# One logarithm instruction over 2048 elements in place of two over 1024, in the attention stage of an eight-core decoder trunk

## The chip, the cores and the metric

The kernel runs on the eight cores of one Trainium2 chip. Each core computes one of the eight sequences of the batch, from input to output, with no traffic between the cores. The metric is the device time of the slowest core in microseconds (us). The engines of a core work in parallel, each with its own instruction stream in a fixed order: TensorE (PE in the profile, its weight loads PEld), VectorE (DVE), ScalarE (ACT), GpSimd (POOL, which here only issues weight transfers) and SyncE (SP, transfers of inputs and outputs). They meet at semaphores, each of which counts finished instructions.

## The reference

Two layers. Each has a half-step SwiGLU, then a token mixer, then a half-step SwiGLU; the mixer is stick-breaking attention in layer 0 and a gated linear recurrence (RG-LRU) in layer 1. The width is 1024, the sequence 2048 tokens, and attention has 16 heads of 64. Only the attention is touched here:

```python
for blk in range(S // Q_BLOCK):
    z = jnp.einsum('bhqd,bhkd->bhqk', q[:, :, t0:L], k[:, :, :L])     # q already scaled by 1/8
    mask = s_idx[None, :] < t_idx[:, None]
    log_keep = jnp.where(mask, jax.nn.log_sigmoid(-z), 0.0)
    later = lax.cumsum(log_keep, axis=3, reverse=True) - log_keep
    w = jnp.where(mask, jnp.exp(jax.nn.log_sigmoid(z) + later), 0.0)
    outs.append(jnp.einsum('bhqk,bhkd->bhqd', w, v[:, :, :L]))
```

With e = exp(z), log_sigmoid(-z) is -ln(1 + e). A weight is e times the exponential of minus the sum of ln(1 + e) over the key itself and all later keys. So each score needs an exponential and a logarithm on ScalarE, and the sum over keys is made by TensorE.

## The kernel before, in words

Activations lie transposed, features on the partitions and tokens along the row. Eight SwiGLU runs (`RUNS`) follow one another; `attention()` stands ahead of the run (0, 1, 0), that is behind the two runs (one per half of the tokens) of the first SwiGLU. All engines' orders are written out by the program when it is built.

The attention has 160 steps (`STEPS`). A step is one pair of heads (`hg`, `hp`), one chunk of 512 queries (`qc`) and one group of 256 keys (`kp`), walked from the latest keys to the earliest. The 256 keys are split by parity into two sets of 128, called `par` 0 and 1; within a step `par` 0 and 1 hold the two keys of each neighbouring pair. A tile of one parity is 128 keys by 2 heads by 512 queries, so 1024 elements per partition. The first step of each chunk touches the diagonal and uses only 256 of the 512 query columns (`first_col` gives 256), so its tiles have 512 elements. There are 32 such first steps, 32 last steps (kp = 0, the end of a chunk), and 96 between them, called middle steps here: for each of eight head pairs 0, 2, 4 and 6. Each of the 128 steps that are not first ones is full, with 512 columns.

What one step i does, and in which order each engine has it:

- ScalarE, function `attention` from line 952: `e_op(i, par)` takes exp of the scores in PSUM (`pairs[0]`) into `e_sb[i % 3]` (the third buffer shares its bytes with the tile `gelu`, and shows under that name); `sp_op(i, par)` takes ln(1 + e) from there into `sp_sb[par]` in bf16 (line 966); `E_op(i)` takes exp of the running sums in PSUM (`pairs[1]`) into `E_sb`, which shows as `nrm`. The order is: e(i+1, 0), E(i), e(i+1, 1), sp(i+1, 0), sp(i+1, 1), and again. All of them are recorded at line 840.
- TensorE, function `attention` from line 736 on, all recorded at line 591: for each parity it waits for `sp_set` and adds the sum over this step's keys to the running sums (`r_mm(i, negUI, par, "local")`, two matmuls of 512 columns, one per head); then `o_mm(i - 1)`, four matmuls of the weights of the step before with the values; `z_mm(i + 1, 1)`, the scores of the next step's second parity; `side(2 * i)`; a wait for `E_set` of step i; then the rest of the sums, again two matmuls per parity (`r_mm(i, negLs, par, "rest")`), which completes the running sums for the steps to come; `z_mm(i + 2, 0)`; and `side(2 * i + 1)`. In a last step `r_zero` clears the sums in place of the rest.
- `side(...)` holds jobs that `side_plan` lays between the attention's matmuls by their costs and due times: projections of queries and keys (`q`, `k`: four matmuls of 512 columns in each half), of values (`v`: eight of 256), of the output (`wo`: four of 512), and modulation vectors (`mod`: sixteen of one column). Their weights come through a ring of three slots that POOL fills. By that plan 22 of the 96 middle steps have nothing or only a `mod` job or two in `side(2 * i)`, and 74 have matmuls of a projection there.
- VectorE, from line 1199: `odd_op(i)` (line 1204) multiplies e of parity 1 by 1 + e of parity 0, in place, and so waits for `sp_set` of parity 1; `w_op(i)` (line 1215) multiplies e by `E_sb` into the weights; and it moves the results of side jobs out of PSUM.

The single tile of each `sp_sb[par]` is reused every step: `sp_op(i, par)` waits until the rest (in a last step the local part) of step i - 1 has read it, each parity for its own matmuls. The event `sp_set` is counted once per parity, and so is `r_mm`.

Of the kernel before, what the change touches and what calls it, by code (L numbers as in the profile page):

```python
# [7 lines left out]
BF16 = mybir.dt.bfloat16  # L8
# [499 lines left out]
def build_once(known):  # L508
# [41 lines left out]
    def scratch(*tiles):  # L550
        with contextlib.ExitStack() as stack:
            return [stack.enter_context(nc.sbuf_tensor(n, list(shape), dt)) for n, shape, dt in tiles]
# [9 lines left out]
    lru_w = {"xb": wxb, "gate": wgate}  # L562
    _, onT0, onT1 = scratch(("run_bytes2", *run_bytes[1:]), ("onT0", [128, KD, 512], F32), ("onT1", [128, KD, 512], F32))
    onT = [onT0, onT1]
    qT, kT, vv0, vv1, oT, e0, e1, sp0, sp1 = scratch(
        ("qT", [128, 2, S], BF16), ("kT", [128, 2, S], BF16), ("vv0", [128, NB, 256], BF16), ("vv1", [128, NB, 256], BF16),
        ("oT", [128, 4, S], BF16), ("e_sb0", [128, 2, 2, 512], F32), ("e_sb1", [128, 2, 2, 512], F32),
        ("sp_sb0", [128, 2, 512], BF16), ("sp_sb1", [128, 2, 512], BF16))
    vv, sp_sb = [vv0, vv1], [sp0, sp1]

    e_sb = [e0, e1, gelu[:, :, :].rearrange("p a (b c) -> p a b c", c=512)]
    E_sb = nrm[:, 0:2, :]
# [14 lines left out]
    def tensor_engine(h):  # L587
        q = Line(h)

        def mm(out, lhsT, rhs, first, final, skip=False):  # L590
            return h.matmul(out, lhsT=lhsT, rhs=rhs, start=first, stop=final, skip_group_check=skip)  # L591
# [148 lines left out]
        def attention():  # L740
            def z_mm(i, par):
                hg, hp, qc, kp = STEPS[i]
                c = first_col(qc, kp)
                if par == 0:
                    q.wait_ge(sig["qkv_set"], ("q", hg, hp, qc))
                    q.wait_ge(sig["qkv_set"], ("k", hg, hp, kp // 2))
                    if i > 0:
                        q.wait_ge(sig["e_set"], (i - 1, 1))
                else:
                    q.wait_ge(sig["e_set"], (i, 0))  # L750
                masked = kp >= 2 * qc
                for s in range(2):
                    pr = slice(64 * s, 64 * s + 64)
                    ins = mm(banks[s][:, c:512], kT[pr, hp, kp * 256 + par * 128:kp * 256 + par * 128 + 128],
                             qT[pr, hp, qc * 512 + c:qc * 512 + 512], True, not masked, skip=masked)
                if masked:
                    for s in range(2):
                        ins = mm(banks[s][:, c:c + 256], ident, masks[par], False, True, skip=True)
                ins.then_inc(sig["z_mm"].sem, sig["z_mm"].mark((i, par)))

            def r_mm(i, m, par, part):
                hg, hp, qc, kp = STEPS[i]
                c = first_col(qc, kp)
                for s in range(2):
                    ins = mm(banks[2 + s][:, c:512], m, sp_sb[par][:, s, c:512], False, True, skip=True)
                ins.then_inc(sig["r_mm"].sem, sig["r_mm"].mark((i, part, par)))

            def r_zero():
                for s in range(2):
                    mm(banks[2 + s], zeros_bf[:, :], hT[:, 0, 0:512], True, True)  # L770

            def o_mm(i):
                hg, hp, qc, kp = STEPS[i]
                c = first_col(qc, kp)
                if i == FIRST[hg, hp, qc]:
                    if i > 0:
                        q.wait_ge(sig["o_set"], STEPS[i - 1][:3])
                    else:
                        q.wait_ge(sig["inv_set"], (0, 1, NT - 1))
                    mm(banks[7], zeros_bf[:, :], hT[:, 0, 0:512], True, True)  # L780
                q.wait_ge(sig["w_set"], i)
                for par in range(2):
                    q.wait_ge(sig["qkv_set"], ("v", hg, 2 * kp + par))
                    for s in range(2):
                        ins = mm(banks[7][64 * s:64 * s + 64, c:512], vv[hg % 2][:, 2 * kp + par, hp * 128 + s * 64:hp * 128 + s * 64 + 64],
                                 w_sb[:, par, s, c:512], False, True, skip=True)
                ins.then_inc(sig["o_mm"].sem, sig["o_mm"].mark(i))

            last = len(STEPS) - 1
            q.wait_ge(sig["zeros_set"], 0)  # L790
            side(-2)
            q.wait_ge(sig[RING_AT_ATTENTION[7][0]], RING_AT_ATTENTION[7][1])
            norm_sum(banks[7], 0, 1, NT - 1)
            side(-1)
            r_zero()
            z_mm(0, 0)
            z_mm(0, 1)
            z_mm(1, 0)
            for i in range(last + 1):
                for par in range(2):  # L800
                    q.wait_ge(sig["sp_set"], (i, par))
                    r_mm(i, negUI, par, "local")
                if i > 0:
                    o_mm(i - 1)
                if i + 1 <= last:
                    z_mm(i + 1, 1)
                side(2 * i)
                q.wait_ge(sig["E_set"], i)
                if i != LAST[STEPS[i][:3]]:
                    for par in range(2):  # L810
                        r_mm(i, negLs, par, "rest")
                elif i < last:
                    r_zero()
                if i + 2 <= last:
                    z_mm(i + 2, 0)
                side(2 * i + 1)
            o_mm(last)
            wait_unit(("wo", 1))
            wo = wview(("wo", 1), 0, 4, D)
            q.wait_ge(sig["E_set"], last)  # L820
            q.wait_ge(sig["o_set"], (3, 1, NT - 1))
            for o in range(KD):
                if o >= 4:
                    q.wait_ge(sig["x_set"], ("wo", 1, o - 4, NT - 1))
                for k in range(4):
                    ins = mm(banks[o % 4], wo[:, k, o * 128:(o + 1) * 128], oT[:, k, cols(NT - 1)], k == 0, k == 3)
                ins.then_inc(sig["wo_mm"].sem, sig["wo_mm"].mark(("wo", 1, o, NT - 1)))
# [8 lines left out]
    def scalar_engine(h):  # L836
        q = Line(h)

        def act(out, in_, func, name, key, **kw):
            h.activation(out=out, in_=in_, func=func, **kw).then_inc(sig[name].sem, sig[name].mark(key))  # L840
# [112 lines left out]
        def attention():  # L953
            def e_op(i, par):
                c = first_col(*STEPS[i][2:])
                q.wait_ge(sig["z_mm"], (i, par))
                if i >= 3:
                    q.wait_ge(sig["w_set"], i - 3)
                act(e_sb[i % 3][:, par, :, c:512], pairs[0][:, :, c:512], AF.Exp, "e_set", (i, par), scale=0.125)

            def sp_op(i, par):
                c = first_col(*STEPS[i][2:])
                q.wait_ge(sig["e_set"], (i, par))
                if i >= 1:
                    q.wait_ge(sig["r_mm"], (i - 1, "local" if i - 1 == LAST[STEPS[i - 1][:3]] else "rest", par))
                act(sp_sb[par][:, :, c:512], e_sb[i % 3][:, par, :, c:512], AF.Ln, "sp_set", (i, par), bias=1.0, scale=1.0)

            def E_op(i):
                c = first_col(*STEPS[i][2:])
                q.wait_ge(sig["r_mm"], (i, "local", 1))  # L970
                if i >= 1:
                    q.wait_ge(sig["w_set"], i - 1)
                act(E_sb[:, :, c:512], pairs[1][:, :, c:512], AF.Exp, "E_set", i)

            for k in range(KD):
                shifted(0, 1, 2, k)
            for part in range(4):
                square(0, 1, 3, part)
            inv_root(banks[7], 0, 1, 3)
            for k in range(KD):  # L980
                shifted(0, 1, 3, k)
            e_op(0, 0)
            e_op(0, 1)
            sp_op(0, 0)
            sp_op(0, 1)
            for i in range(len(STEPS)):
                if i + 1 < len(STEPS):
                    e_op(i + 1, 0)
                E_op(i)
                if i + 1 < len(STEPS):  # L990
                    e_op(i + 1, 1)
                    sp_op(i + 1, 0)
                    sp_op(i + 1, 1)
            q.wait_ge(sig["w_set"], len(STEPS) - 1)

        q.wait_ge(sig["consts_in"], 0)
# [12 lines left out]
    def vector_engine(h):  # L1009
# [190 lines left out]
        def attention():  # L1200
            def odd_op(i):
                c = first_col(*STEPS[i][2:])
                q.wait_ge(sig["sp_set"], (i, 1))
                done(h.scalar_tensor_tensor(out=e_sb[i % 3][:, 1, :, c:512], in0=e_sb[i % 3][:, 0, :, c:512], scalar=1.0,  # L1204
                                            in1=e_sb[i % 3][:, 1, :, c:512], op0=ALU.add, op1=ALU.mult), "odd_set", i)

# [132 lines left out]
```

## Time and profile before

The median of three runs is 3145.74 us (3142.35 to 3380.93). The profiled execution took 3144.51 us; the span of its slowest core is 3142.9 us from first to last instruction, so 1.6 us lie around it.

| engine | busy us on the page of core 4, the slowest | share of the span |
|---|---|---|
| PE (TensorE matmul) | 2889.8 | 92% |
| DVE (VectorE) | 1569.7 | 50% |
| ACT (ScalarE) | 1529.5 | 49% |
| POOL (GpSimd) | 271.1 | 9% |

The first logarithm of the attention starts at 587.9 us and the last step's at 1408.7 us; the stage takes 826 us, from 586 to 1412, about a quarter of the span. Busy time is the sum over instructions of one engine; neighbouring matmuls overlap in the records, so that PE's busy time is not its share of peak. In an idle column the name after `<-` is what ended the wait.

### The profile page before, as it was taken

The numbers are of one execution on the slowest core, as the hardware profiler recorded it, in microseconds if no ns is written. First come the engines' busy times: TensorE is split into PE (matmuls) and PEld (weight loads), VectorE is DVE, ScalarE is ACT, GpSimd is POOL, SyncE is SP. The second block draws the span as 40 slices with busy tenths as digits, with TensorE's granted clock in tenths as the row PEclk, the third lists the DMA queues.
The fourth block names the chain that finished last, engine by engine and source line by source line (L and its number), as shares of the span: only waits on it lengthen the run. The fifth ranks groups of instructions, "written<-read, shape, count | busy, mean of one in ns | idle before, by whom it ended". The sixth has DMA issues, their size and how long they took to land.

```text
span 3142.5 us, 42565 instructions; the slowest of 8 cores (3125.2 to 3142.9 us)
## 1 busy us (share of the span) xinstructions
PE 2912.8 (93%) x14928; PEld 1279.9 (41%) x14928; DVE 1569.0 (50%) x1808; ACT 1529.0 (49%) x1891; POOL 270.6 (9%) x315
## 2 busy tenths in 40 slices
PE   2999999899898998888999999999999999999998
PEld 1444444334343343333444444444444444444443
DVE  1323323577677876784324224224556546556323
ACT  3411311689888887885214114115574565655112
POOL 1110110000000000000101101101100001000110
PEclk8999999999999999999999999999999999999999
DMA  9686665142532032313555555755545455435754
GB/s 204 85 110 84 81 87 74 14 61 35 74 55 34 14 48 41 54 28 44 77 73 71 79 74 75 95 74 68 74 68 73 55 74 74 68 53 80 116 75 87
DMA packets 324620, 220.85 MB, mean 70 GB/s; under 512 B 24128, under 2 KB 314048, under 8 KB 324416
## 3 DMA queue, kind: packets, MB, share of 16 engines
q0 software_dynamic: 315888, 201.22, 47.5%
q1 hardware_dynamic: 8528, 16.93, 1.7%
q8 instruction: 127, 2.08, 0.3%
q14 instruction: 77, 0.63, 0.1%
HBM read 410.93 MB, written 8.39 MB: 133 GB/s over the span
## 4 chain that ended last, share of the span: by engine, by line
PE 82%; ACT 6%; DMA 5%; issue 4%; DVE 3%; POOL 0%; DVEq 0%; ACTq 0%; POOLq 0%
PE bank L591 82%; DMA wslot<-ffn_w_gu 2%; ACT sp_sb L840 2%; DMA wslot<-mod_w 1%; ACT hT L840 1%; DVE nrm L1057 1%; DMA wslot<-sb_w_qkv 1%; ACT nrm L840 1%; ACT L840 1%; DVE xT L1062 1%; ACT e_sb L840 1%; ACT gelu L840 1%; DMA wslot<-sb_w_o 1%; ACT sg L840 0%; DVE nrm L1215 0%
## 5 line engine op out<-in xcount | busy, mean ns | idle before, releaser
L591 PE MATMUL bank<-hT,wslot 128*128 128x512 bf16 x6144 | 1370.0, 381 | 42.6 <-DMA wslot<-ffn_w_gu 23.7
L591 PEld LDWEIGHTS bank<-hT,wslot 128*128 128x128 bf16 x6144 | 597.0, 98 | 770.3 <-issue 82.1
L840 ACT ACTIVATE sg<-bank 128x512 f32<-128x512 f32 x352 | 208.6, 595 | 951.2 <-PE bank L591 950.6
L1160 DVE TENSOR_TENSOR actT<-bank,sg 128x512 bf16<-128x512 f32 x352 | 242.1, 690 | 854.6 <-PE bank L591 649.7
L591 PE MATMUL bank<-actT,wslot 128*128 128x512 bf16 x2816 | 619.2, 380 | 0.9 <-ACT ra L840 0.9
L1062 DVE SCALAR_TENSOR_TENSOR xT<-bank,gsc,xT 128x512 f32<-128x512 f32 x512 | 379.4, 748 | 338.4 <-PE bank L591 334.9
L591 PEld LDWEIGHTS bank<-actT,wslot 128*128 128x128 bf16 x2816 | 275.7, 98 | 335.1 <-issue 6.6
L591 PE MATMUL bank<-sp_sb,cbf 128*128 128x512 bf16 (+1 forms) x1152 | 292.9, 360 | 45.6 <-ACT sp_sb L840 35.0
L1215 DVE TENSOR_TENSOR nrm<-e_sb,nrm 128x2048 bf16<-128x2048 f32 (+1 forms) x107 | 223.7, 2091 | 58.5 <-ACT nrm L840 56.1
L840 ACT ACT_TABLE_LOAD x126 | 161.7, 1283 | 180.6 <-PE bank L591 159.5
L1278 POOL DMA_DIRECT2D wslot<-ffn_w_gu x176 | 153.9, 879 | 1063.5 <-PE bank L591 1063.5
L840 ACT ACTIVATE e_sb<-bank 128x1024 f32<-128x1024 f32 (+1 forms) x214 | 200.2, 935 | 31.9 <-PE bank L591 31.5
L840 ACT ACTIVATE sp_sb<-e_sb 128x1024 bf16<-128x1024 f32 (+1 forms) x214 | 197.0, 969 | 36.9 <-PE bank L591 36.4
L840 ACT ACTIVATE nrm<-bank 128x1024 f32<-128x1024 f32 (+1 forms) x188 | 166.8, 887 | 31.5 <-PE bank L591 27.9
L840 ACT ACTIVATE hT<-nrm,sm 128x512 bf16<-128x512 f32 x192 | 132.4, 721 | 83.6 <-DVE nrm L1057 83.3
L591 PEld LDWEIGHTS bank<-sp_sb,cbf 128*128 128x128 bf16 x1152 | 100.1, 98 | 177.7 <-issue 117.4
L840 ACT ACTIVATE gelu<-xT 128x1024 bf16<-128x1024 f32 x112 | 115.1, 1048 | 99.0 <-DVE xT L1062 57.1
L1204 DVE SCALAR_TENSOR_TENSOR e_sb<-e_sb 128x1024 f32<-128x1024 f32 (+1 forms) x107 | 120.2, 1123 | 71.7 <-ACT sp_sb L840 70.5
L1057 DVE SCALAR_TENSOR_TENSOR nrm<-xT,Asc,nrm 128x512 f32<-128x512 f32 x192 | 135.4, 746 | 37.0 <-ACT nrm L840 25.7
L591 PE MATMUL bank<-qT,kT 64*128 64x512 bf16 (+1 forms) x640 | 119.6, 369 | 15.2 <-ACT e_sb L840 10.9
L840 ACT ACTIVATE gelu<-bank 128x1024 f32<-128x1024 f32 (+1 forms) x146 | 119.2, 829 | 10.2 <-PE bank L591 9.8
L1215 DVE TENSOR_TENSOR nrm<-gelu,nrm 128x2048 bf16<-128x2048 f32 (+1 forms) x53 | 108.6, 2048 | 26.5 <-ACT nrm L840 25.4
(73 smaller groups left out, 1767.9 us busy)
## 6 DMA issues: line engine op xcount, KB each, us to landing
wslot<-ffn_w_gu POOLq DMA_DIRECT2D x176, 512.0 KB, 7.6
wslot<-mod_w POOLq DMA_DIRECT2D x36, 1024.0 KB, 8.4
wslot<-ffn_w_down POOLq DMA_DIRECT2D x32, 1024.0 KB, 8.5
wslot<-ffn_w_down POOLq DMA_DIRECT2D x16, 768.0 KB, 7.3
xT<-x SPq DMA_DIRECT2D x4, 2048.0 KB, 18.3
out<-onT SPq DMA_DIRECT2D x8, 1024.0 KB, 5.0
wxb<-lru_w_in POOLq DMA_DIRECT2D x10, 512.0 KB, 6.5
wgate<-lru_w_in POOLq DMA_DIRECT2D x10, 512.0 KB, 7.2
```

The source lines that it names most:

```text
L591: return h.matmul(out, lhsT=lhsT, rhs=rhs, start=first, stop=final, skip_group_check=skip)
L840: h.activation(out=out, in_=in_, func=func, **kw).then_inc(sig[name].sem, sig[name].mark(key))
L1057: done(h.scalar_tensor_tensor(out=ntmp[k % 2][:], in0=xT[:, k, cols(t)], scalar=Asc[l][:, sub * KD + k:sub * KD + k + 1], in1=inv[i % 2][: ...
L1062: done(h.scalar_tensor_tensor(out=xT[:, o, cols(t)], in0=banks[b][:], scalar=gsc[l][:, sub * KD + o:sub * KD + o + 1], in1=xT[:, o, cols(t ...
L1160: done(h.tensor_tensor(out=actT[:, 2 * pu + cc, cols(t)], in0=banks[2 + n % 2][:], in1=sgs[n % 2][:], op=ALU.mult), "act_set", (*run, n))
L1204: done(h.scalar_tensor_tensor(out=e_sb[i % 3][:, 1, :, c:512], in0=e_sb[i % 3][:, 0, :, c:512], scalar=1.0, in1=e_sb[i % 3][:, 1, :, c:512 ...
L1215: done(h.tensor_tensor(out=w_sb[:, :, :, c:512], in0=e_sb[i % 3][:, :, :, c:512], in1=E_sb[:, :, c:512].unsqueeze(1).broadcast_to([128, 2, ...
L1278: h.dma_start(out=dst, in_=src).then_inc(s_in.sem, s_in.mark(unit, 16))
```

## The change

`sp_sb0` and `sp_sb1` become one tile `sp_sb` of [128, 2, 2, 512] with the parity as a dimension. `sp_op(i)` takes both parities in one ScalarE instruction, 2048 elements per partition in a full step and 1024 in a first one. It counts `sp_set` once. It waits for the exp of parity 1 and for the reading matmuls of parity 1 of the step before, which come after those of parity 0 on their engines. TensorE waits once for `sp_set` ahead of the local sums of both parities, and VectorE's `odd_op` waits for the same event. No matmul, no exponential and no transfer is added, removed or moved in its engine's order.

```diff
-        ("sp_sb0", [128, 2, 512], BF16), ("sp_sb1", [128, 2, 512], BF16))
-    vv, sp_sb = [vv0, vv1], [sp0, sp1]
+        ("sp_sb", [128, 2, 2, 512], BF16))
+    vv = [vv0, vv1]
...
-                    ins = mm(banks[2 + s][:, c:512], m, sp_sb[par][:, s, c:512], False, True, skip=True)
+                    ins = mm(banks[2 + s][:, c:512], m, sp_sb[:, par, s, c:512], False, True, skip=True)
...
             for i in range(last + 1):
+                q.wait_ge(sig["sp_set"], i)
                 for par in range(2):
-                    q.wait_ge(sig["sp_set"], (i, par))
                     r_mm(i, negUI, par, "local")
...
-            def sp_op(i, par):
+            def sp_op(i):
                 c = first_col(*STEPS[i][2:])
-                q.wait_ge(sig["e_set"], (i, par))
+                q.wait_ge(sig["e_set"], (i, 1))
                 if i >= 1:
-                    q.wait_ge(sig["r_mm"], (i - 1, "local" if i - 1 == LAST[STEPS[i - 1][:3]] else "rest", par))
-                act(sp_sb[par][:, :, c:512], e_sb[i % 3][:, par, :, c:512], AF.Ln, "sp_set", (i, par), bias=1.0, scale=1.0)
+                    q.wait_ge(sig["r_mm"], (i - 1, "local" if i - 1 == LAST[STEPS[i - 1][:3]] else "rest", 1))
+                act(sp_sb[:, :, :, c:512], e_sb[i % 3][:, :, :, c:512], AF.Ln, "sp_set", i, bias=1.0, scale=1.0)
...
                 if i + 1 < len(STEPS):
                     e_op(i + 1, 1)
-                    sp_op(i + 1, 0)
-                    sp_op(i + 1, 1)
+                    sp_op(i + 1)
...
             def odd_op(i):
-                q.wait_ge(sig["sp_set"], (i, 1))
+                q.wait_ge(sig["sp_set"], i)
```

## Rows read from the trace of the kernel before

**Rows 1.** The page: ScalarE's busy tenths in 40 slices of the span.

```profile
ACT  3411311699888887885214114115573655655112
```

**Rows 2.** Busy time by engine over the attention stage, with its granted clock.

```profile
core 4: us, PE busy (x) PEld busy (x) DVE busy (x) ACT busy (x) POOL busy (x), PEclk, DMA share, GB/s
586.00:1412.00 826.00, 728.70 (x4592) 299.99 (x4676) 615.16 (x541) 708.25 (x800) 39.20 (x45) 0.98 0.29 42
```

**Rows 3.** Waits in the attention stage: total us, times, longest us.

```profile
ACT sp_sb L840 <- PE bank L591: 55.7, 75, 10.5
PE bank L591 <- ACT sp_sb L840: 38.2, 83, 1.0
...
PE bank L591 <- DMA wslot<-sb_w_qkv: 8.2, 5, 4.5
PE bank L591 <- DMA wslot<-sb_w_o: 7.9, 2, 4.7
PE bank L591 <- DMA wslot<-mod_w: 7.3, 2, 4.4
```

**Rows 4.** One middle step with projection work: start, length, engine, operation, idle before.

```profile
706.90 2.00 ACT L840 ACTIVATE sp_sb<-e_sb 128x1024 bf16<-128x1024 f32 x2 [0.30 <-PE bank L591]
...
709.02 0.13 PEld L591 LDWEIGHTS bank<-sp_sb,cbf 128*128 128x128 bf16 x2 [0.54 <-issue]
709.57 0.62 PE L591 MATMUL bank<-nrm,vv 128*64 128x512 bf16 x4
709.79 1.02 ACT L840 ACTIVATE nrm<-bank 128x1024 f32<-128x1024 f32 x1
...
710.45 1.05 PE L591 MATMUL bank<-wslot,hT 128*128 128x256 bf16 x8
711.33 1.03 PE L591 MATMUL bank<-sp_sb,cbf 128*128 128x512 bf16 x3
...
712.02 2.00 ACT L840 ACTIVATE sp_sb<-e_sb 128x1024 bf16<-128x1024 f32 x2 [0.29 <-remote]
712.29 0.10 PEld L591 LDWEIGHTS bank<-qT,kT 64*128 64x128 bf16 x2 [0.42 <-issue]
```

**Rows 5.** Logarithms in the attention stage by shape: busy us, mean ns, idle before.

```profile
L840 ACT ACTIVATE sp_sb<-e_sb 128x1024 bf16<-128x1024 f32 x174 | 174.3, 1049 | 38.4 <-PE bank L591 36.2 <-remote 1.7
...
L840 ACT ACTIVATE sp_sb<-e_sb 128x512 bf16<-128x512 f32 x40 | 22.8, 622 | 0.0
```

**Rows 6.** A middle step that has only a mod job in its first side slot.

```profile
780.28 1.02 ACT L840 ACTIVATE nrm<-bank 128x1024 f32<-128x1024 f32 x1
...
781.42 0.56 PEld L591 LDWEIGHTS bank<-sp_sb,cbf 128*128 128x128 bf16 x4
...
782.14 2.00 ACT L840 ACTIVATE sp_sb<-e_sb 128x1024 bf16<-128x1024 f32 x2
```

**Rows 7.** A last step and the first step after it.

```profile
714.14 0.13 PEld L591 LDWEIGHTS bank<-sp_sb,cbf 128*128 128x128 bf16 x2 [0.43 <-issue]
...
714.92 1.02 ACT L840 ACTIVATE nrm<-bank 128x1024 f32<-128x1024 f32 x1 [0.40 <-PE bank L591]
...
720.42 1.02 ACT L840 ACTIVATE e_sb<-bank 128x1024 f32<-128x1024 f32 x1 [0.55 <-PE bank L591]
...
721.34 1.05 ACT L840 ACTIVATE sp_sb<-e_sb 128x1024 bf16<-128x1024 f32 x1
```

**Rows 8.** A ScalarE instruction that waits for the one before it on its own engine.

```profile
570.62 0.58 ACT L840 ACTIVATE bank<-bank 128x512 f32<-128x512 f32 x1 [2.42 <-PE bank L591]
571.29 0.60 ACT L840 ACTIVATE nrm<-bank 128x512 f32<-128x512 f32 x1
```

**Rows 9.** TensorE at a wait for a weight transfer.

```profile
814.36 0.57 PE L591 MATMUL bank<-cact,wslot 128*128 128x1 bf16 x16 [4.43 <-DMA wslot<-mod_w]
```

**Rows 10.** Busy time and granted clock of an undisturbed stretch and behind that wait.

```profile
776.00:812.00 36.00, 31.07 (x223) 13.06 (x224) 27.53 (x23) 30.88 (x37) 3.28 (x4) 1.00 0.34 51
814.30:820.00 5.70, 5.40 (x45) 2.32 (x48) 1.30 (x2) 2.67 (x4) 0.88 (x1) 0.50 0.99 93
```

More of the change, by code:

```diff
@@ L564, in build_once @@
     onT = [onT0, onT1]
-    qT, kT, vv0, vv1, oT, e0, e1, sp0, sp1 = scratch(
+    qT, kT, vv0, vv1, oT, e0, e1, sp_sb = scratch(
         ("qT", [128, 2, S], BF16), ("kT", [128, 2, S], BF16), ("vv0", [128, NB, 256], BF16), ("vv1", [128, NB, 256], BF16),
         ("oT", [128, 4, S], BF16), ("e_sb0", [128, 2, 2, 512], F32), ("e_sb1", [128, 2, 2, 512], F32),
-        ("sp_sb0", [128, 2, 512], BF16), ("sp_sb1", [128, 2, 512], BF16))
-    vv, sp_sb = [vv0, vv1], [sp0, sp1]
+        ("sp_sb", [128, 2, 2, 512], BF16))
+    vv = [vv0, vv1]
     e_sb = [e0, e1, gelu[:, :, :].rearrange("p a (b c) -> p a b c", c=512)]
@@ L983, in attention @@
             e_op(0, 1)
-            sp_op(0, 0)
-            sp_op(0, 1)
+            sp_op(0)
             for i in range(len(STEPS)):
```

## The prediction

> **What bounds the kernel now.** First the page's slices, to find the stage: ScalarE is at 8 or 9 tenths only between about 586 and 1412 us, where attention runs [rows 1]. Then the stage by itself: of 826 us TensorE is busy 728.7 and ScalarE 708.3, at a granted clock of 0.98 [rows 2]. Neither is full. Then the waits, to see how the missing 12 to 14% arise: the two engines wait for each other over the logarithm. ScalarE stands idle ahead of a logarithm 75 times, 55.7 us in all, until a matmul is done, and TensorE 83 times, 38.2 us, until a logarithm is done [rows 3]. So a ring of dependences sets the pace, and one step shows it.
>
> Logarithms of neighbouring middle steps start at 706.90 and 712.02, a period of 5.12 us [rows 4]. Followed from one start to the next: two logarithms, 2.00, end at 708.90; the weight load of the second parity's local sums starts at 709.02, 0.12 later; its two matmuls take until the next group starts at 709.57, which is 0.55; `o_mm`, `z_mm` and the first side slot run on TensorE from there to 711.33, 1.76; then the rest sums begin, and 0.69 later, when the first parity's two are through, the next logarithm starts. The sum is 2.00 + 0.12 + 0.55 + 1.76 + 0.69 = 5.12: the whole period, with nothing left over. In it the logarithm of parity 0 is long used by TensorE while that of parity 1 runs, and the rest matmuls of parity 1 run beside the first logarithm. These two overlaps are what the change touches. A second ring runs over the exponential of the sums: E starts at 709.79, 0.77 after that weight load [rows 4].
>
> 22 of the 96 middle steps have little in the first side slot. There the same chain is shorter than ScalarE's own five instructions, the logarithm follows the exponential without idle time [rows 6], and the period is 4.75 us by ScalarE alone (0.95 for each of five instructions, the spacing at which two logarithms of 1.049 make 2.00 [rows 4, 5]).
>
> **ScalarE's saving.** A logarithm of 512 elements takes 622 ns and one of 1024 takes 1049 [rows 5]; the difference, 427 per 512 elements, makes 1049 + 854 = 1903 ns for 2048. That goes against 2.00 us for the pair [rows 4], so 0.10 us is saved per full step. No instruction of 2048 elements stands in ScalarE's trace, so I bound it: with no fixed cost left it would be 4 x 427 = 1.71 (a gain of 0.29), with the whole of both kept 2 x 1049 = 2.10 (a loss of 0.10). I take 1.90, as the line through the two lengths gives it. In a first step the 1024 elements take 1.05 in place of 1.14 [rows 5], hidden in most.
>
> **TensorE's wait for the logarithm.** With one event, both parities' local sums start after the whole logarithm. Two matmuls cost 0.55 with the change of weights at the end and four cost 0.96 (711.33 to 712.29) [rows 4], so two more cost 0.41; from the columns alone it is near 0.43, and I take 0.42. Behind them, in TensorE's order, stand `o_mm`, `z_mm` and the side slot, so all of them move by 0.42, and E(i) on ScalarE, which needs the last local matmul, moves too. What covered this work until now was the run time of the second logarithm, and that cover is gone.
>
> **ScalarE's wait for the rest.** The logarithm now overwrites both halves of one tile and must wait for the rest sums of parity 1, two matmuls later: another 0.42. The exp(i+1, 1), for which it waits too, is no bound in a middle step: E ends 1.02 after its start, the exponential starts some 0.95 behind E's start and is done about 3.4 us after the end of the logarithm, while the rest needs 3.9.
>
> **A middle step then.** With projection work in the slot: 1.90 + 0.12 + 0.97 + 1.76 + 1.11 = 5.86, against 5.12: +0.74. With little in the slot TensorE reaches the rest sums before E is done. E starts 0.12 + 0.77 + 0.42 = 1.31 after the logarithm's end and ends at 2.33; the weight load of the rest followed E's end of 781.30 by 0.12 [rows 6], the first matmul some 0.03 later, and the rest takes 0.69 + 0.42 = 1.11 to release the logarithm. The period is 1.90 + 2.33 + 0.15 + 1.11 = 5.49 against 4.75, again +0.74. So the two kinds come out alike, and 96 x 0.74 = 71 us.
>
> **Last and first steps.** Between the logarithm of a last step at 712.02 [rows 4] and that of the full step two further on, at 721.34 [rows 7], lie 9.32 us. After the last step E already waits for the local sums (0.40 idle, and it starts 0.78 after their weight load at 714.14) [rows 7]. TensorE's order runs without a pause from there to the exponential at 720.42, which waits for it, so this moves by 0.42. At the end comes a new wait of ScalarE for itself: the logarithm followed the exponential 0.92 after its start (720.42 to 721.34) by overlapping it [rows 7], and now it needs the exponential finished. An instruction that needs the one before it started 0.09 after that one's end (570.62 + 0.58 to 571.29) [rows 8], so 1.02 + 0.09 - 0.92 = +0.19. With 0.10 saved the pair of steps gets +0.51. Where the first step has projection work in its own slot, or TensorE waits for its logarithm, half-width rest and local pairs (0.21 each) come on top; the dearest of these get +0.85. Over 31 pairs I take 0.6: 19 us.
>
> **VectorE** gets its odd product at the same event as before, the end of the second half, and its weights still depend on E. They are ready 2.33 + 0.24 + 2.29 = 4.9 us after the logarithm's end, and `o_mm` of the next step asks for them after 5.9 + 1.1: no cost. **Weight transfers** lose nothing; nine waits of TensorE for them, 8.2 + 7.9 + 7.3 = 23.4 us in all [rows 3], shrink where a slower TensorE reaches the weights later, by at most about 0.5 each: -4 us.
>
> **Sum.** 71 + 19 - 4 = +86 us on an execution of 3144.5 us (span 3142.9 and 1.6 around it), 3230.5; the median of the runs shown, 3145.7, lies 1.2 above that execution, which is less than the sum's own error. I predict **3230 us**, 2.7% slower. The bounds of the merged logarithm (-0.19 to +0.20 a step on 160 steps) give this case its own range, 3200 to 3262.
>
> A rule would have it otherwise. ScalarE's instructions follow each other at 0.95 us for 1024 elements, of which 854 ns are the elements and about 0.1 is fixed [rows 4, 5]. "ScalarE: Activation LUTs" of the Trainium skill, section "Rules for kernel authors", has a budget of about 0.3 us for each ACTIVATE beside the elements (with its bias as a pointer), by which 160 saved instructions would be an estimate of 48 us gained; its section "What ACT_TABLE_LOAD costs" adds that back-to-back instructions overlap by about 93 ns, with which the spacing here agrees.
>
> **Rivals.** *Not slower: ScalarE sets the pace.* If the chain through TensorE had slack wherever the cuts fall (light slots, E hidden behind an exponential), only the saving would stay: 160 x 0.10 = 16 us, 3129. For it speaks ScalarE's 4.75 us period in the light steps [rows 6]; against it the 75 waits ahead of a logarithm [rows 3] and that 5.12 is filled by the chain. It decides from the point at which both delayed pairs of matmuls fit in idle time, which for 74 middle steps is zero. Chance 0.08. The skill's budget named above is on this rival's side.
>
> *Only one pair counts.* If the wait for the rest of parity 1 is hidden, say behind the exponential, a middle step gets 0.42 - 0.10 = 0.32, 96 of them 31 us, and pairs of last and first steps some 9: 3144.5 + 40 = 3184. Against it: the rest sums were already last ahead of the logarithm, by 0.29 and 0.30 us of idle time [rows 4]. Chance 0.15.
>
> *The clock falls too.* TensorE's idle time grows to about 1.1 us in one piece each step. Its longest wait for a logarithm now is 1.0 us [rows 3], and a stretch full of such steps keeps a granted clock of 1.00; behind a wait of 4.43 us [rows 9] the clock is 0.50, the lower level of 1.2 GHz [rows 10]. At that level TensorE's terms of a step, 0.97 + 1.76 + about 0.8, would double, +3.5 us; if it befell one middle step in four, 24 x 3.5 = 84 us more: 3314. The idle piece is nearer to 1.0 than to 4.4. Chance 0.12. "Perfetto Trace Analysis" of the Trainium skill, section "Matmul Optimizations", asks for matmuls back to back in batches because the engine scales its power with use; that is this rival.
>
> **The numbers.** The forecast has 0.60, and 0.05 is left for what I don't see. The range is **3180 to 3275**: it holds the forecast with its bounds and the one-pair case, and leaves out the gain (0.08) and most of the clock case. No change can be told from the measurement within about 2%, which is 3083 to 3209. Faster by over 2% would need 0.4 us per step, which nothing offers: 0.02. Slower by over 2%: most of the forecast (0.55), the clock case and a little of the rest: 0.69. Within 2%: 0.29.
>
> **What would show it.** In the profile after: one logarithm of 1.90 us per full step; logarithms of middle steps 5.86 and 5.49 us apart; four local matmuls together behind the logarithm, with TensorE idle about 1.1 us ahead of them; idle time of ScalarE ahead of E (0.4) and ahead of the logarithm (0.6); a stage of some 912 us; nothing changed outside it; a granted clock near 0.98. I am wrong if ScalarE has no idle time ahead of the logarithm, if the merged instruction is far from 1.90, or if the clock of the stage falls.

## The result and the profile after

The changed kernel is slower. Over the runs taken with the kernel before, the ratio is 1.0332, 95% interval 1.0296 to 1.0369; a second comparison on another occasion gave 1.0303, interval 1.0260 to 1.0346. On the 3144.5 us execution that the prediction summed on, these are +104 and +95 us, against +86 predicted. Executions in which one die shows a much lower granted clock, two of the four of before in the first comparison among them, are left out of the ratios. The others of that comparison took 3142.4 and 3145.7 us before and 3239.4, 3248.2 and 3267.2 us after.

The profiled execution took 3267.2 us with a span of 3265.7, which is 122.8 us above before. Three pieces add up to it, read from the start of the first and of the last logarithm of the stage. The first starts at 609.75 us in place of 587.93: +21.8, in the part ahead of attention, which the change does not touch. From the first to the last logarithm it is 924.5 us in place of 820.7: +103.8. The part behind is 2.8 us shorter. The windows of the two kernels over 100 to 300 us, far ahead of attention, show what the first piece is; before stands first:

```profile
100.00:300.00 200.00, 190.34 (x994) 88.34 (x1012) 60.98 (x93) 43.51 (x64) 23.18 (x27) 0.97 0.70 95
```

```profile
100.00:300.00 200.00, 193.47 (x888) 84.11 (x904) 56.51 (x86) 39.32 (x57) 21.88 (x25) 0.83 0.74 88
```

The third column from the right is the granted clock, 0.97 and 0.83. So 22 us of this one execution are a clock that fell ahead of the change, on this core and its neighbour, core 3; in the second profile of the same kernel (below) the first logarithm starts at 581.7 and the span is 3234.7. The stage is what the change moved. One middle step of it, in the timeline of the changed kernel (start, length, engine, line, operation, idle time before):

```profile
711.19 1.91 ACT L840 ACTIVATE sp_sb<-e_sb 128x2048 bf16<-128x2048 f32 x1 [0.71 <-PE bank L591]
...
713.21 0.56 PEld L591 LDWEIGHTS bank<-sp_sb,cbf 128*128 128x128 bf16 x4 [1.32 <-issue]
713.24 1.02 PE L591 MATMUL bank<-sp_sb,cbf 128*128 128x512 bf16 x4 [0.86 <-ACT sp_sb L840]
714.19 0.14 PEld L591 LDWEIGHTS bank<-nrm,vv 128*64 128x64 bf16 x4 [0.42 <-issue]
...
714.42 1.02 ACT L840 ACTIVATE nrm<-bank 128x1024 f32<-128x1024 f32 x1 [0.41 <-PE bank L591]
...
715.95 1.03 PE L591 MATMUL bank<-sp_sb,cbf 128*128 128x512 bf16 x4
...
717.07 1.91 ACT L840 ACTIVATE sp_sb<-e_sb 128x2048 bf16<-128x2048 f32 x1 [0.71 <-PE bank L591]
```

From 711.19 to 717.07 the period is 5.88 us, where [rows 4] had 5.12. The ring can be followed as before: the logarithm 1.91; 0.11 to the weight load of the local sums; 0.98 for four matmuls, which stand together now with TensorE idle for 0.86 ahead of them; 1.76 to the rest sums at 715.95; and 1.12 from there to the next logarithm. Both new idle pieces of ScalarE are in the rows: 0.41 ahead of E and 0.71 ahead of the logarithm. A light middle step runs from 699.78 to 705.30, and a last step and a first step from 717.07 over 722.03 to 726.95:

```profile
699.78 1.91 ACT L840 ACTIVATE sp_sb<-e_sb 128x2048 bf16<-128x2048 f32 x1 [0.71 <-PE bank L591]
...
705.30 1.91 ACT L840 ACTIVATE sp_sb<-gelu 128x2048 bf16<-128x2048 f32 x1 [0.35 <-PE bank L591]
...
722.03 1.06 ACT L840 ACTIVATE sp_sb<-gelu 128x1024 bf16<-128x1024 f32 x1
...
725.78 1.02 ACT L840 ACTIVATE e_sb<-bank 128x1024 f32<-128x1024 f32 x1 [0.55 <-PE bank L591]
...
726.95 1.91 ACT L840 ACTIVATE sp_sb<-e_sb 128x2048 bf16<-128x2048 f32 x1
```

That is 5.52 us (before 4.75) and 4.96 + 4.92 = 9.88 us for the pair (before 9.32 in [rows 4, 7]). The waits of the stage, 609 to 1537 us, show the same as totals; they answer to [rows 3]:

```profile
PE bank L591 <- ACT sp_sb L840: 141.9, 127, 2.0
...
ACT sp_sb L840 <- PE bank L591: 106.5, 111, 10.1
...
ACT nrm L840 <- PE bank L591: 81.5, 149, 2.9
...
PE bank L591 <- DMA wslot<-mod_w: 10.9, 2, 7.9
PE bank L591 <- DMA wslot<-sb_w_qkv: 9.1, 3, 4.1
...
PE bank L591 <- DMA wslot<-sb_w_o: 5.4, 2, 4.3
```

TensorE waits for a logarithm 127 times (there are 128 full steps), 141.9 us in place of 38.2; ScalarE waits for the matmuls ahead of a logarithm for 106.5 in place of 55.7. The waits for weights are 25.4 us in place of 23.4 on this core; as a mean over the eight cores they are 18.9 in place of 21.7, and 17.6 in the second profile. And the logarithms by shape, which answer to [rows 5]:

```profile
L840 ACT ACTIVATE sp_sb<-e_sb 128x2048 bf16<-128x2048 f32 x87 | 166.2, 1910 | 74.0 <-PE bank L591 72.3
```

### The profile page after: what moved, and what is told of

Same layout as the page of the kernel before. It is cut to its first block, busy times and chain, and to the rows that moved or that the text cites. A ratio compares the mean times of both kernels' runs of the same rounds, so it can differ in the third digit from the quotient of the medians.

```text
span 3265.7 us, 41673 instructions; the slowest of 8 cores (3219.4 to 3265.7 us)
## 1 busy us (share of the span) xinstructions
PE 2916.7 (89%) x14644; PEld 1289.8 (39%) x14928; DVE 1570.4 (48%) x1808; ACT 1523.7 (47%) x1731; POOL 270.6 (8%) x315
## 4 chain that ended last, share of the span: by engine, by line
PE 76%; ACT 12%; DMA 5%; issue 4%; DVE 3%; POOL 0%; DVEq 0%; ACTq 0%; POOLq 0%
PE bank L591 76%; ACT sp_sb L840 7%; DMA wslot<-ffn_w_gu 2%; DMA wslot<-mod_w 1%; DVE nrm L1055 1%; ACT hT L840 1%; ACT L840 1%; DVE xT L1060 1%; DMA wslot<-sb_w_qkv 1%; ACT nrm L840 1%; ACT gelu L840 1%; DMA wslot<-sb_w_o 1%; ACT e_sb L840 1%; ACT sg L840 0%; ACT ra L840 0%
## 5 line engine op out<-in xcount | busy, mean ns | idle before, releaser
L591 PE MATMUL bank<-actT,wslot 128*128 128x512 bf16 x2760 | 628.1, 386 | 4.4 <-ACT ra L840 0.9
L591 PE MATMUL bank<-sp_sb,cbf 128*128 128x512 bf16 (+1 forms) x1106 | 268.2, 361 | 149.6 <-ACT sp_sb L840 141.9
L840 ACT ACTIVATE sp_sb<-e_sb 128x2048 bf16<-128x2048 f32 (+1 forms) x107 | 187.3, 1751 | 75.9 <-PE bank L591 72.3
```

## The experiments

Theory: the ring through TensorE is lengthened by two pairs of matmuls, 0.42 us each, one per moved wait, less 0.10 us that the longer instruction saves. Rivals: only one of the two waits counts; the long instruction itself costs; and the surplus over the clean step sums is lost clock, or weight waits. A clean step is one with a granted clock of 1.00 and no weight wait in it or just ahead of it. Three of the ratios below (1.0114, 1.0105 and 0.9921) are differences of under 2%, and the interval of each leaves out 1.

### The changed kernel once more

> The changed kernel again, beside the kernel before on the same chip. Theory (a ring of dependences through TensorE, lengthened by two pairs of matmuls, 0.42 us each, less 0.10 us of ScalarE): 5.88 us between logarithms of middle steps with projection work and 5.52 in light ones, ratio 1.030 to 1.034. If part of the 1.033 measured first came from the first SwiGLU, where two cores of that profile ran at a lower clock before attention began, this run's attention stage is as long (some 918 us between the first and the last logarithm) but the ratio is nearer to 1.030.

Ratio 1.0303 (1.0260 to 1.0346). On its slowest core the stage has 920.9 us between the first and the last logarithm, and on the eight cores 913 to 921, where before has 817 to 822. As means over the cores the stage costs 100 us in the first profile (913 to 926 us) and 96 in the second. The part ahead of attention is not longer here: the first logarithm starts at 581.7 on that core.

### The two waits apart, and together with two logarithms

> Kernel before with two logarithms as they were; only TensorE waits for the second before the local sums of either parity. Theory: 0.42 us per step, middle steps 5.12 to 5.54 and light ones 4.75 to 5.17, last steps 4.42 to 4.84; 128 full steps x 0.42 = 54 us, ratio 1.017. Rival (only the wait for the rest counts, this one is hidden): middle steps stay at 5.12, ratio 1.000.

```diff
             for i in range(last + 1):
+                q.wait_ge(sig["sp_set"], (i, 1))
                 for par in range(2):
-                    q.wait_ge(sig["sp_set"], (i, par))
                     r_mm(i, negUI, par, "local")
```

Two neighbouring middle steps and a last one, ScalarE's timeline:

```profile
717.53 2.00 ACT L840 ACTIVATE sp_sb<-e_sb 128x1024 bf16<-128x1024 f32 x2 [0.29 <-PE bank L591]
...
720.85 1.02 ACT L840 ACTIVATE nrm<-bank 128x1024 f32<-128x1024 f32 x1 [0.41 <-PE bank L591]
...
723.09 2.00 ACT L840 ACTIVATE sp_sb<-e_sb 128x1024 bf16<-128x1024 f32 x2 [0.29 <-PE bank L591]
...
727.94 1.14 ACT L840 ACTIVATE sp_sb<-gelu 128x512 bf16<-128x512 f32 x2
```

The middle step is 5.56 us, the last one 4.85; E now waits 0.41, the logarithm 0.29 as before. Light middle steps are 5.18. That is +0.43 in every full step, as the theory has it and not the rival. The stage grew to 871 to 885 us on the eight cores, some 60 more than before, where 54 was expected: the steps give 0.43 x 127 = 55, and the rest is of the size of the lost clock described further below. The ratio is 1.0250 (1.0203 to 1.0296), above the 1.017 expected. Of this excess only the few us in the stage are in this profile, whose execution took 3209 us. The other three have two or three cores each of 3215 to 3231 us at mean clocks of 0.965 to 0.973, beside cores of 3177 to 3202 us at 0.974 to 0.985, and no profile of theirs exists; that part stays open.

> Kernel before with two logarithms and two waits on TensorE as they were; only the first logarithm waits for the rest sums of parity 1 as well. Theory: 0.42 us per middle step, 5.12 to 5.54 and 4.75 to 5.17, last steps unchanged at 4.42, since they have no rest sums; 96 x 0.42 = 40 us and 2 or 3 us in first steps, ratio 1.014. Rival (the rest is hidden behind the exponential): 5.12 stays, ratio 1.000.

```diff
-                    q.wait_ge(sig["r_mm"], (i - 1, "local" if i - 1 == LAST[STEPS[i - 1][:3]] else "rest", par))
+                    q.wait_ge(sig["r_mm"], (i - 1, "local" if i - 1 == LAST[STEPS[i - 1][:3]] else "rest", 1))
```

```profile
702.50 2.00 ACT L840 ACTIVATE sp_sb<-gelu 128x1024 bf16<-128x1024 f32 x2 [1.89 <-PE bank L591]
...
705.39 1.02 ACT L840 ACTIVATE nrm<-bank 128x1024 f32<-128x1024 f32 x1
...
708.05 2.00 ACT L840 ACTIVATE sp_sb<-e_sb 128x1024 bf16<-128x1024 f32 x2 [0.73 <-PE bank L591]
```

5.55 us, with the idle time now ahead of the logarithm (0.73 in place of 0.30) and none ahead of E. Light steps 5.18, last steps 4.42 as before. Ratio 1.0114 (1.0082 to 1.0146), 36 us where 40 to 43 were expected. The rival with a hidden rest falls too.

> Both waits moved, but the logarithm still in two instructions. Theory: the two costs add, middle steps 5.96 and 5.59 (0.84 over before), last steps 4.84; against the changed kernel 0.09 us more in each full step and up to 0.19 less where the merged logarithm waits for the exponential before it, so 1.033 to 1.036. Rival (the instruction of 2048 elements itself costs, by its length or by a wait for its own engine): this run is faster than the changed kernel.

The edit is both of the diffs above.

```profile
719.88 2.00 ACT L840 ACTIVATE sp_sb<-e_sb 128x1024 bf16<-128x1024 f32 x2 [0.72 <-PE bank L591]
...
723.21 1.02 ACT L840 ACTIVATE nrm<-bank 128x1024 f32<-128x1024 f32 x1 [0.41 <-PE bank L591]
...
725.87 2.00 ACT L840 ACTIVATE sp_sb<-e_sb 128x1024 bf16<-128x1024 f32 x2 [0.72 <-PE bank L591]
```

5.99 us, 5.61 in light steps, 4.85 in last ones: the two costs add, 0.43 + 0.43. Ratio 1.0353 (1.0314 to 1.0392). That it lies in the expected range is in part luck: the clean steps make 96 x 0.86 + 31 x 0.43 = 96 us, and the stage is 116 us longer as a mean over the cores; the rest goes with the clock, which is lowest in this run (below). In the steps themselves the two logarithms can be compared with the one. The changed kernel is 0.11 per middle step below (5.88 for 5.99), which is what the long instruction saves, and 0.11 above in last steps (4.96 for 4.85), where the merged logarithm must wait for the exponential. So the instruction of 2048 elements is not the loss; it is the only gain in the change.

### Which way is bound: work moved out of the ring

> The changed kernel with o_mm of the step before moved ahead of TensorE's wait for the logarithm, where its 0.55 us fill idle time. Theory: the way over TensorE gets 0.55 shorter, and the way over the exponential of the sums becomes the bound at 5.50 to 5.52 in both kinds of middle steps; 74 x 0.37 = 27 us back and a few us in last and first steps, ratio 1.018 to 1.021. Rival (the two moved waits cost by the semaphore, not by what stands behind them in TensorE's order): no change from 1.030.

```diff
+                if i > 0:
+                    o_mm(i - 1)
                 q.wait_ge(sig["sp_set"], i)
                 for par in range(2):
                     r_mm(i, negUI, par, "local")
-                if i > 0:
-                    o_mm(i - 1)
```

Middle steps are 5.52 us of both kinds, as expected: with 0.55 us out of TensorE's way, the ring over E is the bound. But the ratio is 1.0254 (1.0225 to 1.0283), not 1.018 to 1.021. The timeline of core 1, with a granted clock of 0.97 over attention, has the reason in the first step:

```profile
701.08 0.62 PE L591 MATMUL bank<-nrm,vv 128*64 128x512 bf16 x4 [0.92 <-DVE nrm L1213]
...
702.39 0.60 ACT L840 ACTIVATE nrm<-bank 128x512 f32<-128x512 f32 x1 [1.45 <-PE bank L591]
```

Moved ahead of the local sums, `o_mm` makes TensorE wait 0.92 us for VectorE's weights of the last step, since a first step's logarithm is half as long and leaves less time for them, and E waits behind both. First steps went mostly from 4.92 to 5.18 us and last ones only from 4.96 to 4.83, where I had counted some us back. On the four cores with such a clock the 32 first steps take 14 us more than in the changed kernel's second profile, the 31 last steps 6 less and the middle steps 28 less, as means. It is the same mistake in kind as the change itself: a wait put ahead of work that did not need it.

### Without the wait for the rest: two tiles for the logarithms

> The changed kernel with two tiles for the logarithms, used in turn, so that a logarithm waits for the rest sums of two steps ago; the room comes from using two tiles for the exponentials in place of three. Theory: without the wait for the rest, a middle step of either kind is the ring through the local sums and the exponential of the sums: 1.91 + 0.12 + 0.77 + 0.42 + 0.92 + 1.02 + 0.09 = 5.25, last steps stay at 4.96; 74 x 0.13 + 22 x 0.5 + 31 x 0.59 = 39 us over before, ratio 1.012. Rival (TensorE's wait for the whole logarithm alone carries the loss): 5.5 us and a ratio of 1.02 or more.

```diff
-    e_sb = [e0, e1, gelu[:, :, :].rearrange("p a (b c) -> p a b c", c=512)]
+    e_sb = [e0, e1]
+    sp_sb = [spa, gelu[:, 0, :].bitcast(BF16).rearrange("p (a b c) -> p a b c", a=2, b=2)]
...
-                if i >= 3:
-                    q.wait_ge(sig["w_set"], i - 3)
+                if i >= 2:
+                    q.wait_ge(sig["w_set"], i - 2)
...
-                if i >= 1:
-                    q.wait_ge(sig["r_mm"], (i - 1, "local" if i - 1 == LAST[STEPS[i - 1][:3]] else "rest", 1))
-                act(sp_sb[:, :, :, c:512], e_sb[i % 3][:, :, :, c:512], AF.Ln, "sp_set", i, bias=1.0, scale=1.0)
+                if i >= 2:
+                    q.wait_ge(sig["r_mm"], (i - 2, "local" if i - 2 == LAST[STEPS[i - 2][:3]] else "rest", 1))
+                act(sp_sb[i % 2][:, :, :, c:512], e_sb[i % 2][:, :, :, c:512], AF.Ln, "sp_set", i, bias=1.0, scale=1.0)
```

```profile
703.28 1.91 ACT L841 ACTIVATE sp_sb<-e_sb 128x2048 bf16<-128x2048 f32 x1
...
705.31 0.56 PEld L592 LDWEIGHTS bank<-sp_sb,cbf 128*128 128x128 bf16 x4 [0.41 <-issue]
...
706.46 1.02 ACT L841 ACTIVATE nrm<-bank 128x1024 f32<-128x1024 f32 x1 [0.35 <-PE bank L592]
707.38 1.02 ACT L841 ACTIVATE e_sb<-bank 128x1024 f32<-128x1024 f32 x1
...
708.49 1.91 ACT L841 ACTIVATE gelu<-e_sb 128x2048 bf16<-128x2048 f32 x1
```

Middle steps of either kind are 5.21 us (5.25 expected), and side jobs hardly matter to them: nearly all of those with two jobs take 5.21 too. Ratio 1.0105 (1.0087 to 1.0123), 33 us above before (39 expected). The logarithm follows its exponential with no idle time that TensorE causes: 708.40 to 708.49 is the 0.09 us of [rows 8].

> The kernel before (two logarithms, two waits) with two tiles per parity for the logarithms, by using two tiles for the exponentials in place of three. Theory: the wait for the rest leaves the ring; a middle step is then ScalarE's 4.75, or TensorE's own work where both side slots are full: 0.55 + 1.76 + 0.96 + 0.32 + 0.88 + 0.43 = 4.90; 74 x 0.2 = 15 us less than before, ratio 0.995. Rival (the third exponential tile is needed, or TensorE's clock or gaps hold the pace): ratio 1.000 or above.

The same edit on the kernel before, with its two logarithms and two waits: `sp_sb[i % 2][par]`, and a wait for `r_mm` of step i - 2 and the same parity. ScalarE's timeline of core 5:

```profile
758.56 2.00 ACT L840 ACTIVATE gelu<-e_sb 128x1024 bf16<-128x1024 f32 x2
...
763.43 2.00 ACT L840 ACTIVATE sp_sb<-e_sb 128x1024 bf16<-128x1024 f32 x2
...
768.09 2.00 ACT L840 ACTIVATE gelu<-e_sb 128x1024 bf16<-128x1024 f32 x2
```

Most middle steps take 4.87 or 4.66 us, with no idle time ahead of a logarithm. Ratio 0.9921 (0.9903 to 0.9939): 25 us below before, better than the 0.995 expected, since part of the steps run at 4.66 and steps with two jobs fell with the others. This version beats both kernels, the one before by 0.8%, and it has two logarithms. Against the merged one with the same tiles it is 1.8% faster, and what lies between the two is only the merging.

### The surplus: does idle TensorE cost clock?

In the changed kernel a few middle steps take 7.2 to 7.5 us where their neighbours take 5.88. Windows of the step from 1389.20 and of its successor, in the changed kernel (granted clock, DMA share and GB/s are the last three columns):

```profile
1389.20:1395.08 5.88, 4.09 (x23) 1.46 (x21) 2.73 (x3) 4.75 (x5) 0.00 (x0) 1.00 0.00 0
1395.08:1402.55 7.47, 5.43 (x21) 1.65 (x20) 5.02 (x4) 4.87 (x5) 0.00 (x0) 0.77 0.00 0
```

No transfer moves in either, and the second has a granted clock of 0.77, a mix of 1.0 and the lower level of 0.5. This step costs 1.6 us more than its neighbour.

> The changed kernel with three more matmuls of 512 columns in every step but the first of a chunk, by zero weights onto the running sums (they add zero), just ahead of TensorE's wait for the logarithm: they fill some 0.65 us of its idle 0.86 there. Theory (the single middle steps of 7.2 to 7.6 us in the changed kernel are steps at the lower clock, which the new idle time brings): middle steps stay at 5.88 and 5.52, those of 7.2 to 7.6 outside weight waits vanish, attention is 5 to 10 us shorter, ratio 1.027 against 1.030. Rival (those steps come from waits for weight transfers alone): they stay, and the ratio too.

```diff
+                if i not in FIRST.values():
+                    for s in (0, 1, 0):
+                        mm(banks[2 + s], zeros_bf[:, :], hT[:, 0, 0:512], False, True, skip=True)
                 q.wait_ge(sig["sp_set"], i)
```

The stage by windows and the wait for the logarithm, in the changed kernel (its second profile) and then with the filling matmuls, each on its slowest core:

```profile
581.73:1502.63 920.90, 735.64 (x4577) 305.25 (x4661) 613.01 (x539) 699.33 (x637) 39.20 (x45) 0.96 0.26 38
```

```profile
PE bank L591 <- ACT sp_sb L840: 141.5, 127, 2.0
```

```profile
582.65:1488.04 905.39, 815.18 (x5041) 336.01 (x5042) 612.40 (x539) 698.77 (x637) 39.10 (x45) 0.98 0.26 39
```

```profile
PE bank L591 <- ACT sp_sb L843: 52.7, 101, 1.1
```

With 3 x 128 = 384 more matmuls (381 more weight loads in the rows; some matmul records are missing) the stage is shorter: 899 to 905 us over the eight cores in place of 913 to 921. Core by core that is 8 to 18 us, 13 in the mean, where 5 to 10 were expected. Middle steps stay at 5.88 and 5.52, the steps of 7.2 to 7.5 are gone (7.6 remains, a step with three side jobs that took 6.84 before), and the clock of the stage is 0.98 in place of 0.96. The ratio is 1.0265 (1.0238 to 1.0292).

The clock of all cores says the same. Added up from the granted clock between the first and the last logarithm, TensorE runs at the lower level for 34 us per core before, for 61 and 57 us in the two profiles of the changed kernel, and for 26 us with the filling matmuls; with both waits and two logarithms it is 90 us. From the third step on, steps with a granted clock under 0.93 and no weight wait in them or just ahead of them number 4 on all eight cores together before, 56 and 45 in the changed kernel, 1 with the filling, and 104 with both waits and two logarithms. So most of the surplus over the clean steps is clock that the new idle time costs. The second profile of the changed kernel is from another chip than the filled one, but the merged kernel with two tiles, measured on the same chip as the filled one, has 57 such steps, so the chip is not the reason. Weight waits are a small part of the 13 us, 17.6 us per core in the second profile and 15.4 here. What rests on the profiles alone is the gain in time: the intervals of the two ratios (1.0303 and 1.0265) overlap.

## Why the prediction came out as it did

The direction, the cause and the period of each kind of step were right; the size was 9 to 18 us short. The step that failed is the clock, which the sum put at nothing and which cost about 10 us. By its steps:

- **ScalarE's saving**: 1.90 us forecast for 2048 elements, 1.91 measured; 0.10 per full step forecast, 0.11 between the run with both waits and the changed kernel.
- **TensorE's wait** and **ScalarE's wait for the rest**: 0.42 each forecast, 0.43 each when made alone, and they add. "That cover is gone" is what the rows show: 141.9 us of waiting for logarithms.
- **A middle step**: 5.86 and 5.49 forecast, 5.88 and 5.52 measured. 96 x 0.77 = 74 us where 71 stood.
- **Last and first steps**: the pair +0.56 (9.32 to 9.88) in the example, where +0.51 was worked out and 0.6 taken as a mean. Over the clean steps of the slowest core it is 0.53 for a last one and 0.05 for a first one, 18 us in all for 19. The new wait of ScalarE for itself is there, a little dearer than priced: the exponential starts at 725.78, the logarithm at 726.95, 1.17 later in place of 0.92, so +0.25 for +0.19. It starts 0.15 after the end of the exponential (725.78 + 1.02 = 726.80), where the 0.09 of [rows 8] was taken.
- **Weight transfers**: -4 us was forecast, and the waits fell by 3 and 4 us as a mean over the eight cores of the two profiles after. A single core can go the other way: they are 25.4 us on the slowest core of the first profile and 18.0 on that of the second, against 23.4 before.
- **The clock**: this is the step that failed. As a rival it was priced for one middle step in four, with 3.5 us each, and given 0.12; in the sum it was nothing. What happened is between the two. On the core of the first profile three middle steps without a weight wait had a mixed clock and took 7.24, 7.42 and 7.47 us, 1.3 to 1.6 more than usual (the one of 7.42 had a mixed clock before as well, and took 6.64), and three last steps took 5.73, 6.28 and 6.49 us where 4.96 is usual. Set against the same steps before, the steps with a mixed clock and no weight wait are 9.7 us dearer than clean ones in the first profile and 10.5 in the second. The reason that the prediction gave for nothing was a misreading: "a stretch full of such steps keeps a granted clock of 1.00" stands behind the longest wait of 1.0 us, but the waits for a logarithm in the stretch of [rows 10], 776 to 812 us, are two of 0.35 us. And "the idle piece is nearer to 1.0 than to 4.4" was true (0.86 and 1.3 us, where about 1.1 was forecast) and decided nothing. By its own sign the prediction was wrong here: the clock of the stage fell from 0.98 to 0.96. With the filling matmuls it is 0.98 again. That agrees with what "Perfetto Trace Analysis" of the Trainium skill, section "Matmul Optimizations", asks for, matmuls back to back in batches.

The two waits for a logarithm in the stretch of [rows 10], before the change:

```profile
779.54 0.59 PE L591 MATMUL bank<-sp_sb,cbf 128*128 128x512 bf16 x2 [0.35 <-ACT sp_sb L840]
...
807.98 0.59 PE L591 MATMUL bank<-sp_sb,cbf 128*128 128x512 bf16 x2 [0.35 <-ACT sp_sb L840]
```

The account of the stage is then 74 + 18 = 92 us for the steps and 9.7 for the clock in the first profile and 10.5 in the second. The steps with weight waits add 2.3 in the first and take 2.3 off in the second. These make 104 and 100 us, which is what the slowest cores show (924.5 and 920.9 against 820.7). The first comparison's ratio has besides the profiled execution, in which the clock fell ahead of attention, before the change has any effect; of its other executions no profile exists.

Of the rivals, *ScalarE sets the pace* fell with the light steps: even there the merged logarithm cost 0.77. The runs show a saving of 0.11 us for a merged pair, whose two instructions already overlapped (2.00 us for two of 1.049). The budget of about 0.3 us per ACTIVATE that "ScalarE: Activation LUTs" of the Trainium skill has in its section "Rules for kernel authors", by which the estimate was a gain of 48 us, is not what this merging saves. *Only one pair counts* fell with the two runs that moved one wait each.

## What to carry to other kernels

Before merging two instructions, ask who uses the first one's result while the second one runs, and who frees the first one's buffer: each of these is cover, and here it was worth 0.43 us twice against 0.11 saved. Where a ring of engines has no slack, the cost of a moved wait is the work that used to run under cover between the old point of the wait and the new one, here two matmuls each time, and it can be read from one step's timeline to a few hundredths. If the ring closes through a buffer, a second buffer opens it: that edit gave 25 us to the kernel before and 62 to 71 to the merged one.

## What the runs showed that was not expected

TensorE work that computes nothing made the attention stage of the changed kernel 13 us shorter as a mean over the cores. With idle pieces of 0.86 to 1.3 us in every full step, each far below the 4.43 us of [rows 9], single stretches came at the lower clock: 0.77 over a step with no transfer in flight. With about 0.65 us of each filled all of these but one went. The kernel with both waits and two logarithms, which idles a little more (147.1 us of waits for logarithms against 141.5), had the lowest clock of all in its stage, 0.95.
